# A MoE block's overflow table behind its first pair, its output bias as one stacked product, its last sums on GpSimd

## The chip, the cores and the metric

One core of one Trainium2 chip. The metric is the device time of one launch in microseconds (us), and a lower one is better. The kernel before took 1461.4 us (median of 3 runs, 1461.2 to 1462.32).

## The reference, cut to what matters

One layer of a streaming encoder on 512 tokens of width 1024: two attention groups, a cross-attention over 256 memory rows, and a mixture of experts in which each token goes to 4 of 32 experts. All in float32. The change lies in the experts and in the last norm:

```python
logits = hf @ w_router + b_router
top_vals, top_idx = top_k(logits, 4)
gates = softmax(top_vals)
def expert_block(xb, e):
    gu = xb @ w_gu[e] + b_gu[e]                    # 1024 -> 2048
    gate, lin = minimum(gu[:, :1024], 7), clip(gu[:, 1024:], -7, 7)
    act = (lin + 1) * (gate * sigmoid(1.702 * gate))
    return act @ w_down[e] + b_down[e]             # 1024 -> 1024
x = x + sum over a token's picks of gate * expert_block(...)
y = rmsnorm(x, g_final)
```

Over all tokens the term of b_down is a product of its own: the gates by expert (512 x 32) times b_down (32 x 1024).

## The kernel before, in words

Five engines run programs of their own and meet at semaphores: TensorE (PE), VectorE (DVE), ScalarE (ACT), GpSimd (POOL) and SyncE (SP), whose queue issues the large transfers. Attention and the router take the first 435 us; from there on the kernel is a loop over **items**. An item is one expert with up to 64 of its tokens (up to 80 for the 16 fullest experts). There are 32 items here, numbers 0 to 31, since no expert has more tokens than its item holds. Were there more, up to 32 **overflow** items would follow; a table says which token sits in which of their slots. The kernel always builds that table, and here it comes out empty.

For each item, 12 MB of weights come from HBM: four chunks of w_gu of 2 MB (`load_gu`, L615 of the page) and four chunks of w_down of 1 MB (`load_down`, L618). They go into six ring slots, so a chunk is loaded only when the product that read its place before is done: SP waits for `s_gused` or `s_dused`, in program order. PE multiplies the gate and linear halves (`gate_lin`, L1186 and L1194), turns them by transposes (L1245, L1250), multiplies by w_down (`down`, L1262 and L1271), and adds the rows back to their tokens by products with a 0/1 matrix (`spread`, L1154), with the rows split into two rounded parts (y_hi, y_lo). ACT copies and takes the sigmoid; DVE adds biases, clamps, multiplies (`activate`), prepares the 0/1 matrix (`slot_tokens`, L2386) and adds spread tiles to X (`add_tile`, L2411). POOL gathers each item's rows of x from HBM (`rows_in`, L2599 and L2602) and adds the rows that an item holds beyond 64 to a scratch tensor in HBM, acc_dram (`rows_add`).

On every engine, items 0 and 1 are written out; then a loop of 14 rounds takes two items each (`pair(i)`: products of items 2i and 2i+1, down products of items 2i-1 and 2i); the last two items are written out again. The overflow table stands before the loop. PE's part is 16 products into bank 4 (L1309) between item 1's gate and item 0's down product. `overflow_out` is DVE's: nine small instructions that carry bank 4 into the slot table and raise `s_overdone`. PE waits for `s_overdone` ahead of its loop, POOL ahead of its fourth gather.

At the end, `spread_bias` (L1165) adds gates times b_down to each of four token tiles, as plain float32 products with K = 128, of which 96 rows are zero. SP loads the last item's four w_down chunks (L669), the four tiles of acc_dram between the second and third of them (L667). DVE adds these four to X (L2486), then the last item's rows (`add_last`, L2499), and applies the final norm (`final_rows`, L2504) with g_final, which SP loads at the loop's start (L637).

Of the kernel before, what the change touches and what calls it, by code (L numbers as in the profile page):

```python
# [15 lines left out]
P = 128  # L16
T = 512
# [143 lines left out]
def build(nc, x, mem, g_mix, w_in, w_gla_gate, b_gla_gate, g_gla_head, w_out, g_mem_q, g_mem_kv,  # L161
# [6 lines left out]
    with ExitStack() as ctx:  # L168
# [3 lines left out]
        def sem(name):  # L172
# [16 lines left out]
        VGb = sb("VGb", [P, 2048])  # L189
        RGb = sb("RGb", [P, 2048])  # L190
        STb = sb("STb", [P, 2048])
        q_at = nc.sbuf_base
# [61 lines left out]
        neg_v0 = QGb[:, 968:972]  # L254
        pad_row = QGb[:, 972:973]
        neg_slot = QGb[:, 973:974]
        b_rt = QGb[:, 976:1008]
# [7 lines left out]
        gates_T = STb[P - E:P, 1536:2048]  # L265
        bias_rows = H[P - E:P, 6:8, :].rearrange("p a b -> p (a b)")
        no_rows = H[0:P - E, 6:8, :].rearrange("p a b -> p (a b)")
        no_gates = STb[0:P - E, 1536:2048]

# [20 lines left out]
        oh_over = RGb[:, 1536:2048].rearrange("p (n e) -> p n e", n=16)  # L290
        over_slot = RGb[:, 0:16 * C].rearrange("p (n c) -> p n c", n=16)

# [13 lines left out]
        x_rows = H[0:C, 0:2, :].rearrange("p a b -> p (a b)")  # L306
        y_extra = H[0:C - CS, 2:4, :].rearrange("p a b -> p (a b)")
        g_fin = H[:, 4:6, :].rearrange("p a b -> p (a b)")
        fl = MIX[:, :, :].rearrange("p a b -> p (a b)")
        xs = [fl[:, KT * CP * n:KT * CP * (n + 1)].rearrange("p (k c) -> p k c", k=KT) for n in range(2)]  # L310
        over_rhs = fl[:, 2 * KT * CP:2 * KT * CP + 16 * 3 * MORE].rearrange("p (n c) -> p n c", n=16)
        gl_rows = [A[:, 0:1536], VGb[:, 0:1536]]
# [5 lines left out]
        sums_at_end = [gu_half for s in (4, 5) for gu_half in (ring[:, s, 0:D], ring[:, s, 2 * D:3 * D])]  # L318
        bias_gates = STb[:, 1536:2048]
        bias_rhs = H[:, 6:8, :].rearrange("p a b -> p (a b)")  # L320

# [25 lines left out]
                                for name, at in (("y_hi", v_at), ("y_lo", v_at + 4096),  # L347
                                                 ("slot_tok", mix_at + 4 * 1536))]


# [24 lines left out]
        s_bd = sem("b_down_loaded")  # L375
        s_gfin = sem("g_final_loaded")
        s_w = [sem(f"ring_slot_loaded_{s}") for s in range(6)]
        s_chi = sem("chunk_hi_ready")
# [206 lines left out]
        def _(sp):  # L585
# [50 lines left out]
            sp.dma_start(bias_rows, b_down[0]).then_inc(s_bd, 16)  # L636
            sp.dma_start(g_fin, g_final.rearrange("(a d) -> a d", a=1).broadcast_to([P, D])).then_inc(s_gfin, 16)  # L637
            for c in range(4):
# [18 lines left out]
            with sp.Fori(1, pairs + 1) as i:  # L657
# [3 lines left out]
                load_item_down(2 * i, item(2 * i))  # L661
            d = item(2 * pairs + 1)
            for c in range(4):
# [5 lines left out]
                sp.dma_start(last_down_w(c), down_rows(d, c)).then_inc(s_m[4 + c], 16)  # L669
            for n, (i, a, b) in enumerate(FINAL):  # L670
                sp.wait_ge(s_fout, n + 1)
                sp.dma_start(out[0, i * P:(i + 1) * P, a:b], xn[:, i, a:b]).then_inc(s_out, 16)
# [4 lines left out]
        def _(pe):  # L677
# [520 lines left out]
            def gate_lin(t, b, big, more=True, spreads=False, bias=False, extras=None):  # L1198
                if isinstance(t, int) and t == 0:
                    pe.wait_ge(s_xhalf, 1)  # L1200
                else:
                    pe.wait_ge(s_xs, t + 1)
                for c in range(4):

                    def rows_complete():
                        if isinstance(t, int) and t == 0 and c == 0:
                            pe.wait_ge(s_xs, t + 1)

                    def before_last():
                        if not spreads:  # L1210
                            return
                        if c == 0 and big:
                            pe.wait_ge(s_yrow, extras)
                        if c == 1:
                            pe.wait_ge(s_oh, t - 1)
                            pe.wait_ge(s_ylo, t - 1)
                            if bias:
                                pe.wait_ge(s_bd, 16)
# [87 lines left out]
            x_transpose(2, 0, False)  # L1306
            pe.wait_ge(s_over, 1)
            for n in range(16):
                last = mm(psum[0:C, SET[0][1], 0:3 * MORE], lhsT=over_slot[:, n, :], rhs=over_rhs[:, n, :],  # L1309
                          start=n == 0, stop=n == 15)  # L1310
# [26 lines left out]

            with pe.Fori(1, pairs) as i:
                pair(i)
# [407 lines left out]
        def _(dve):  # L1747
# [466 lines left out]
            def gates_out():  # L2214
                wait_filled(dve, ("tgate",))
                took(("tgate",), gates_of(bank(("tgate",))[:, 0:E], dst))
                wait_filled(dve, ("gatesT",))
                took(("gatesT",), v.tensor_copy(gates_T, bank(("gatesT",))[P - E:P, :]))

# [201 lines left out]
            xT_out(0, 0, True)  # L2421
            v.memset(no_rows, 0.0)
            ch.link(v.memset(no_gates, 0.0))
            gates_out()
# [43 lines left out]

            with dve.Fori(1, pairs) as i:
                pair(i)  # L2470
# [11 lines left out]
            y_out(t, 0, False)  # L2482
            for i in range(TT):
                dve.wait_ge(s_x[i], 48)
                dve.wait_ge(s_radd, 2 * t + 1)
                v.tensor_tensor(X[:, i, :], X[:, i, :], sums_at_end[i], ALU.add).then_inc(s_radd, 1)  # L2486
            for half in range(2):
# [3 lines left out]
                                       y_hi[at, half, :].bitcast(F32), ALU.mult, ALU.subtract).then_inc(s_ylo, 1)  # L2491
            dve.wait_ge(s_radd, 2 * t + 5)
# [25 lines left out]
        def _(pool):  # L2518
# [121 lines left out]
            rows_add(pairs, column(2 * pairs - 1))  # L2640
            pool.wait_ge(s_scat, 16 * pairs + 16)


# [30 lines left out]
```

## Time and profile before

| what | value |
|---|---|
| median of 3 runs | 1461.4 us |
| the profiled execution, its span | 1462.58 us, 1460.8 us |
| PE busy | 1436.3 us (98%) |
| DVE, ACT, POOL busy | 604.9, 329.7, 90.5 us |
| DMA in the loop (slices from 440 us on) | 9 tenths busy or more, 362 to 416 GB/s |
| chain that ended last | PE 84%, DMA 13% |
| granted TensorE clock, mean | 0.998 |

The page divides the span into 40 slices and gives the busy share of each engine; the chain is followed back from the last instruction. A matmul's end is modelled in the profile, so a busy PE says little by itself. What counts is which wait ended last: where the chain names PE pieces one after another, PE sets the pace, and where it names a weight load, the DMA queue does.

### The profile page before, as it was taken

Reading aid. Unit: us, or ns where it says so; the run is one execution under the profiler, and the core shown is the slowest. Engines: PE = TensorE matmul, PEld = TensorE weight load, DVE = VectorE, ACT = ScalarE, POOL = GpSimd, SP = SyncE. Lnnn points to the kernel's source line nnn. Section 1 sums busy time; section 2 is a strip of 40 time slices with the busy share of each in tenths; the row PEclk is TensorE's granted clock in tenths of the full one; section 3 lists DMA queues with packets and bytes.
Section 4 is the critical chain, followed back from the end, with each engine's and each line's share of the span. In section 5 each row is a group of like instructions: output and inputs, shape, how many; then the busy total and the mean of one; then the engine's idle time right before and its main releaser. Section 6 shows DMA issues by size and latency. Waiting matters only on the chain.

```text
span 1460.8 us, 21715 instructions
## 1 busy us (share of the span) xinstructions
PE 1436.3 (98%) x8480; PEld 733.5 (50%) x8480; DVE 604.9 (41%) x1041; ACT 329.7 (23%) x478; POOL 90.5 (6%) x194
## 2 busy tenths in 40 slices
PE   9999999999999999999999999999999999999997
PEld 7878788888893433333333333333333333333333
DVE  4443665447256323343233333323343233334327
ACT  6164776336130101011010110100111010101113
POOL 0011110000000000000000000000000000000000
PEclk9999999999999999999999999999999999999999
DMA  9011153323549999999999999999999999999995
GB/s 351 5 59 59 58 202 116 131 104 116 222 150 362 369 403 390 412 397 408 408 408 408 396 409 406 405 408 401 410 407 410 407 408 410 400 410 407 409 415 226
DMA packets 96411, 463.15 MB, mean 317 GB/s; under 512 B 8369, under 2 KB 8402, under 8 KB 63602
## 3 DMA queue, kind: packets, MB, share of 16 engines
q1 hardware_dynamic: 91442, 451.92, 78.1%
q0 software_dynamic: 3328, 9.44, 2.3%
q10 hardware_dynamic: 1600, 1.21, 0.3%
q8 instruction: 29, 0.48, 0.1%
q14 instruction: 12, 0.10, 0.0%
HBM read 456.26 MB, written 7.34 MB: 317 GB/s over the span
## 4 chain that ended last, share of the span: by engine, by line
PE 84%; DMA 13%; DVE 1%; SPq 1%; ACT 1%; issue 0%; DVEq 0%; ACTq 0%
PE psum L1186 25%; PE psum L694 18%; DMA ring<-in_w_gu 13%; PE psum L1262 12%; PE psum L1194 8%; PE psum L1154 4%; PE psum L1271 3%; PE psum L1245 2%; PE psum L920 2%; PE psum L878 2%; PE psum L734 2%; PE psum L1145 1%; PE psum L1031 1%; PE psum L866 1%; PE psum L891 1%; PE psum L1165 0%
## 5 line engine op out<-in xcount | busy, mean ns | idle before, releaser
L1186 PE MATMUL psum<-ring,MIX 128*64 128x512 f32 x2048 | 458.9, 596 | 6.4 <-DMA ring<-in_w_gu 6.0
L1186 PEld LDWEIGHTS psum<-ring,MIX 128*64 128x64 f32 x2048 | 140.8, 137 | 293.4 <-issue 288.3
L2411 DVE TENSOR_TENSOR X<-X,psum 128x1024 f32<-128x1024 f32 x60 | 73.3, 1221 | 262.5 <-PE psum L1154 245.1
L694 PE MATMUL psum<-ring_split,H_hi 128*128 128x512 f32 (+1 forms) x448 | 131.0, 377 | 0.3 <-DVE VGb L1874 0.3
L1262 PE MATMUL psum<-ring,RGb 128*64 128x512 f32 x512 | 120.0, 601 | 0.0
L1194 PE MATMUL psum<-ring,MIX 128*32 128x512 f32 x1024 | 119.4, 597 | 0.0
L1262 PE MATMUL psum<-ring,A 128*64 128x512 f32 x512 | 117.6, 599 | 0.3 <-DVE X L2411 0.3
L1709 ACT ACTIVATE y_hi<-psum,KDb 64x512 fp32r<-64x512 f32 x62 | 42.4, 684 | 296.4 <-PE psum L1262 296.0
L2398 DVE TENSOR_SCALAR H<-psum,KDb 16x256 f32<-16x256 f32 x64 | 30.6, 478 | 162.0 <-PE psum L1262 161.3
L694 PEld LDWEIGHTS psum<-ring_split,H_hi 128*128 128x128 f32 x448 | 81.3, 188 | 15.3 <-DVE VGb L1874 0.6
L1695 ACT ACTIVATE VGb<-psum 128x1024 f32<-128x1024 f32 x16 | 16.4, 1026 | 297.8 <-PE psum L1186 297.8
L1771 DVE TENSOR_TENSOR ring_split<-ring,ring_split 128x2048 fp32r<-128x2048 f32 x30 | 67.5, 2287 | 33.1 <-ACT ring_split L1418 32.8
L2405 DVE SCALAR_TENSOR_TENSOR y_lo<-psum,KDb,y_hi 64x512 fp32r<-64x512 f32 x62 | 46.5, 750 | 78.1 <-ACT y_hi L1709 77.1
L694 PE MATMUL psum<-H_hi,ring_split 128*128 128x512 f32 x224 | 70.1, 390 | 0.0
L1194 PEld LDWEIGHTS psum<-ring,MIX 128*32 128x32 f32 x1024 | 28.5, 109 | 80.2 <-issue 77.6
L1262 PEld LDWEIGHTS psum<-ring,A 128*64 128x64 f32 x512 | 33.6, 136 | 63.1 <-issue 52.8
L1262 PEld LDWEIGHTS psum<-ring,RGb 128*64 128x64 f32 x512 | 32.7, 136 | 61.1 <-issue 59.9
L1418 ACT ACTIVATE ring_split<-ring 128x2048 fp32r<-128x2048 f32 x30 | 55.9, 1913 | 26.6 <-DMA ring<-in_w_mv 11.7
L1271 PE MATMUL psum<-ring,RGb 128*32 128x256 f32 x960 | 58.0, 382 | 0.0
L1154 PE MATMUL psum<-y_hi,slot_tok 128*128 128x512 f32 x128 | 56.9, 445 | 0.0
L1695 ACT ACTIVATE A<-psum 128x1024 f32<-128x1024 f32 x16 | 16.4, 1024 | 177.2 <-PE psum L1186 177.2
L2334 DVE TENSOR_TENSOR MIX<-psum,gcols 128x320 f32<-128x320 f32 x32 | 14.2, 486 | 96.0 <-PE psum L1145 96.0
(356 smaller groups left out, 1706.1 us busy)
## 6 DMA issues: line engine op xcount, KB each, us to landing
ring<-in_w_gu SPq DMA_DIRECT2D x128, 2048.0 KB, 22.1
ring<-in_w_down SPq DMA_DIRECT2D x128, 1024.0 KB, 21.4
ring<-in_w_in SPq DMA_DIRECT2D x4, 2048.0 KB, 8.6
ring<-in_w_out SPq DMA_DIRECT2D x2, 2048.0 KB, 7.7
ring<-in_w_mk SPq DMA_DIRECT2D x2, 2048.0 KB, 7.8
ring<-in_w_mv SPq DMA_DIRECT2D x2, 2048.0 KB, 8.1
ring<-in_w_mq SPq DMA_DIRECT2D x2, 2048.0 KB, 7.8
ring<-in_w_mo SPq DMA_DIRECT2D x2, 2048.0 KB, 8.1
```

Source lines behind the costliest of these rows:

```text
L694: ins = mm(dst, lhsT=lhs(a, k), rhs=rhs(b, k), start=n == 0 and j == 0, stop=n == KT - 1 and j == 2)
L1154: last = mm(psum[:, bank, :], lhsT=slot_tok[:, half, i * P:(i + 1) * P], rhs=y[:, half, :], start=term == 0, stop=stop and term == 1)
L1186: last = mm(psum[h:h + CS, SET[b][u], :], lhsT=xs[b][:, k, 0:CS], rhs=gu_w(c)[:, k2, a:a + 512], start=k == 0, stop=k == KT - 1)
L1194: last = mm(psum[CX * q:CX * q + CX, SET[b][2], :], lhsT=xs[b][:, k, CS:CP], rhs=gu_w(c)[:, k2, q * 512:q * 512 + 512], start=k == 0, stop ...
L1262: last = mm(psum[h:h + CS, to, :], lhsT=act_m[:, f % 4, f // 4, :], rhs=w[:, k2, half * 512:half * 512 + 512], start=f == 0, stop=f == KT - 1)
L1271: last = mm(psum[CX * q:CX * q + CX, to, 0:256], lhsT=act_x[:, f % 4, f // 4, :], rhs=down_w(c)[:, k2, q * 256:q * 256 + 256], start=f == ...
L1418: go(chunk_part(name, 0)[:, 4 * u:4 * u + 4, :], slot(s)[:, 4 * u:4 * u + 4, :], ACT.Copy).then_inc(s_chi, 1)
L1695: ins = go(gl_rows[b][:, 0:1024].rearrange("p (a b) -> p a b", a=2), psum[:, BANK[b]:BANK[b] + 2, :], ACT.Copy)
L1709: ins = go(y_hi[at, h if b == 0 else 1 - h, :], psum[at, to, :], ACT.Copy, scale=gate_col[b][at, :])
L1771: v.tensor_tensor(chunk_part(name, 1)[:, ks, :], slot(s)[:, ks, :], chunk_part(name, 0)[:, ks, :].bitcast(F32), ALU.subtract)\
L2405: ins = v.scalar_tensor_tensor(y_lo[at, half, :], psum[at, bank, :], gate_col[b][at, :], y_hi[at, half, :].bitcast(F32), ALU.mult, ALU.sub ...
L2411: v.tensor_tensor(X[:, i, :], X[:, i, :], psum[:, 6:8, :].rearrange("p a b -> p (a b)"), ALU.add)\
```

## The change

1. **The table moves.** On PE, DVE and POOL the first pair of the loop is written out, the loop starts at 2, and the overflow table's work stands between the two. The products themselves stay the same.
2. **The bias becomes one rounded product.** The K = 128 rows that were 96 zeros and 32 values now hold 32 zeros and three stacked parts: rounded gates with rounded b_down, the gates' remainder with rounded b_down, rounded gates with b_down's remainder. The operands are of the type float32r, as y_hi and y_lo are. DVE makes the parts (`bias_parts`, and two instructions more in `gates_out`).
3. **GpSimd adds the sums.** The four additions of acc_dram's tiles go from DVE to POOL, behind its last scatter; `add_last` waits for them (`s_sums`).
4. **The last loads change order.** Tiles 2 and 3 of acc_dram come behind the last two w_down chunks, and g_final behind these, into a ring slot.

```diff
@@ sync
             sp.dma_start(bias_rows, b_down[0]).then_inc(s_bd, 16)
-            sp.dma_start(g_fin, g_final...broadcast_to([P, D])).then_inc(s_gfin, 16)
...
             for c in range(4):
                 if c == 2:
                     sp.wait_ge(s_scat, 16 * pairs + 16)
-                    for i in range(TT):
-                        sp.dma_start(sums_at_end[i], acc_dram[i * P:(i + 1) * P, :]).then_inc(s_x[i], 16)
+                    load_sums(0)
+                    load_sums(1)
                 sp.wait_ge(s_gused, 8 * pairs + 4 + c + 1)
                 sp.dma_start(last_down_w(c), down_rows(d, c)).then_inc(s_m[4 + c], 16)
+            load_sums(2)
+            load_sums(3)
+            sp.dma_start(g_fin, g_final...broadcast_to([P, D])).then_inc(s_gfin, 16)
@@ tensor
             x_transpose(2, 0, False)
-            pe.wait_ge(s_over, 1)
-            for n in range(16):
-                last = mm(psum[0:C, SET[0][1], 0:3 * MORE], lhsT=over_slot[:, n, :], rhs=over_rhs[:, n, :], ...)
-            last.then_inc(s_overt, 1)
+            def overflow_table():
+                (the same five lines)
             wait_emptied(pe, ("tgate",))
...
             rows_transpose(1, 1, True)
-            pe.wait_ge(s_overdone, 1)
...
-            with pe.Fori(1, pairs) as i:
+            pair(1)
+            overflow_table()
+            pe.wait_ge(s_overdone, 1)
+            with pe.Fori(2, pairs) as i:
                 pair(i)
@@ vector
+            def bias_parts():
+                dve.wait_ge(s_bd, 16)
+                ch.link(v.tensor_copy(bias_rhs[3 * E:P, :], bias_rows))
+                v.tensor_copy(bias_rhs[E:2 * E, :], bias_rows)
+                v.tensor_copy(bias_rhs[2 * E:3 * E, :], bias_rows)
+                v.tensor_tensor(bias_rhs[3 * E:P, :], bias_rows, bias_rhs[3 * E:P, :].bitcast(F32), ALU.subtract)\
+                    .then_inc(s_bias, 1)
...
             overflow_picks()
+            bias_parts()
             overflow_rows()
             xT_out(2, 0, False)
-            overflow_out()
...
-            with dve.Fori(1, pairs) as i:
+            pair(1)
+            overflow_out()
+            with dve.Fori(2, pairs) as i:
                 pair(i)
...
-            for i in range(TT):
-                dve.wait_ge(s_x[i], 48)
-                dve.wait_ge(s_radd, 2 * t + 1)
-                v.tensor_tensor(X[:, i, :], X[:, i, :], sums_at_end[i], ALU.add).then_inc(s_radd, 1)
...
             def add_last(n):
+                dve.wait_ge(s_sums, i + 1)
                 dve.wait_ge(s_lastp, n + 1)
@@ gpsimd
-            pool.wait_ge(s_overdone, 1)
             rows_in(3, column(3), C)
             rows_add(0, 0)
             rows_in(4, column(4), CS)
             rows_add(1, 1)
+            pool.wait_ge(s_overdone, 1)
...
             pool.wait_ge(s_scat, 16 * pairs + 16)
+            for i in range(TT):
+                pool.wait_ge(s_x[i], 48)
+                pool.wait_ge(s_radd, 4 * pairs + 1)
+                g.tensor_tensor(X[:, i, :], X[:, i, :], sums_at_end[i], ALU.add).then_inc(s_sums, 1)
```

How PE's program runs before, from the end of item 1's gate products to item 0's down products (MIX holds an item's rows, ring the weights; what stands in brackets is waited for):

```order
L1186 MATMUL psum<-ring,MIX 64x512 x8
L1145 MATMUL psum<-ident,H 128x64 x8
L1309 MATMUL psum<-MIX,RGb 80x96 [waits overflow_onehots_ready]
L1309 MATMUL psum<-MIX,RGb 80x96 x15
L1262 MATMUL psum<-ring,A 64x512 [waits item_chunk_loaded_0,bank_emptied_by_dve]
L1262 MATMUL psum<-ring,A 64x512 x3
L1271 MATMUL psum<-ring,A 32x256 x8
```

PE's program in the change, from the end of the first pair (item 3's transposes) to the loop's first gate products (item 4):

```order
L1251 MATMUL psum<-ident,VGb 128x128 x3
L1256 MATMUL psum<-ident,VGb 128x128 x4
L1251 MATMUL psum<-ident,VGb 128x128 x4
L1317 MATMUL psum<-MIX,H 80x96 [waits overflow_onehots_ready]
L1317 MATMUL psum<-MIX,H 80x96 x15
L1349 UNCONDITIONAL_BRANCH [waits overflow_rows_in_table]
L1349 ISA
L1233 ISA [waits item_xT_ready]
L1192 MATMUL psum<-ring,MIX 64x512 [waits item_chunk_loaded_4]
```

The 16 table products, and the wait for the table's rows (`s_overdone`), now stand between item 3's transposes and item 4's products.

DVE's program in the change at the same place, the end of item 3's `activate` and what follows:

```order
L2404 TENSOR_TENSOR RGb<-RGb,STb 128x768 [waits item_gate_sigmoid_ready,item_dve_step]
L2405 SCALAR_TENSOR_TENSOR RGb<-RGb 128x768 [waits item_dve_step]
L2410 TENSOR_SCALAR slot_tok<-VGb,KDb 64x512 x4
L2196 TENSOR_SCALAR KDb<-psum,KDb 80x32 [waits overflow_table_filled]
L2197 TENSOR_TENSOR KDb<-KDb,psum 80x32 [waits dve_step]
L2198 TENSOR_TENSOR KDb<-KDb,psum 80x32
L2327 CAST KDb<-KDb 16x32 [waits dve_step]
L2211 COPY slot_table<-KDb 64x32 x2
L2215 COPY slot_table<-psum 64x32 x2
L2216 COPY slot_table<-psum 16x32
L2495 UNCONDITIONAL_BRANCH [waits dve_step]
```

The instructions of `overflow_out` (L2196 to L2216), which before ran in a pause of DVE, now come behind item 3's `activate` and the four 0/1 matrices.

## Rows read from the trace of the kernel before

**Rows 1.** Chain that ended last, later part: start us, us, what.
```profile
937.62 23.03 DMA ring<-in_w_gu
...
1242.80 5.30 PE psum L1262 x24
...
1369.40 5.30 PE psum L1262 x24
...
1383.42 23.60 DMA ring<-in_w_gu
```

**Rows 2.** Timeline of PE: start us, us, engine line op out<-in [idle before <-releaser].
```profile
484.06 2.87 PE L1309 MATMUL psum<-MIX,RGb 128*80 128x96 f32 x32
...
499.36 13.95 PE L1186 MATMUL psum<-ring,MIX 128*64 128x512 f32 x64
...
561.42 13.95 PE L1186 MATMUL psum<-ring,MIX 128*64 128x512 f32 x64
```

**Rows 3.** Timeline of DVE, from item 2's rows to the end of the first pair.
```profile
484.17 0.69 DVE L2340 TENSOR_TENSOR MIX<-psum,gcols 128x512 f32<-128x512 f32 x1 [8.67 <-PE psum L1145]
486.96 0.30 DVE L2185 TENSOR_SCALAR KDb<-psum,QGb 80x32 f32<-80x32 f32 x1 [2.11 <-PE psum L1309]
...
489.11 0.17 DVE L2351 COPY KDb<-bguT 128x16 f32<-128x16 f32 x1
...
568.74 1.99 DVE L2386 TENSOR_SCALAR slot_tok<-VGb,KDb 64x512 fp32r<-64x512 f32 x4
```

**Rows 4.** SP's loads around 560 us: durations ns, issue times, time to landing.
```profile
L618 SPq DMA_DIRECT2D ring<-in_w_down x1: 372/372/372, 560.2 to 560.2; - x1
...
DMA to landing us min/median/max: 11.8/11.8/11.8
...
L615 SPq DMA_DIRECT2D ring<-in_w_gu x1: 372/372/372, 565.3 to 565.3; - x1
...
DMA to landing us min/median/max: 11.7/11.7/11.7
```

**Rows 5.** The same view, w_gu loads into a dry queue: windows 369.0:369.4, then 467.7:468.0.
```profile
DMA to landing us min/median/max: 7.4/7.4/7.4
...
DMA to landing us min/median/max: 9.2/9.2/9.2
```

**Rows 6.** Timeline of PE at both ends; last, a window's busy times, PEclk, DMA.
```profile
1.10 5.08 PE L705 MATMUL psum<-ones 128*128 128x128 f32 x28 [1.10 <-POOL ones L2521]
...
1445.02 2.05 PE L1369 MATMUL psum<-ident,ones 128*128 128x128 f32 x16
...
1450.36 0.39 PE L1154 MATMUL psum<-y_lo,slot_tok 128*128 128x512 f32 x1
...
1455.40:1460.80 5.40, 0.00 (x0) 0.00 (x0) 2.19 (x3) 0.63 (x4) 0.00 (x0) 0.50 0.74 291
```

**Rows 7.** Timeline of PE in the last items.
```profile
1411.68 1.88 PE L1165 MATMUL psum<-H,STb 128*128 128x512 f32 x4
...
1438.00 7.09 PE L1262 MATMUL psum<-ring,RGb 128*64 128x512 f32 x32
```

**Rows 8.** SP's last loads: fourth sum, then last w_down chunk, as in rows 4.
```profile
L667 SPq DMA_DIRECT2D ring<-acc_scratch x1: 1211/1211/1211, 1422.0 to 1422.0; - x1
...
DMA to landing us min/median/max: 15.4/15.4/15.4
...
L669 SPq DMA_DIRECT2D ring<-in_w_down x1: 2150/2150/2150, 1424.6 to 1424.6; - x1
...
DMA to landing us min/median/max: 17.8/17.8/17.8
```

**Rows 9.** Timeline of DVE at the end.
```profile
1441.35 4.63 DVE L2486 TENSOR_TENSOR X<-X,ring 128x1024 f32<-128x1024 f32 x4
...
1447.67 3.67 DVE L2499 TENSOR_TENSOR X<-X,psum 128x512 f32<-128x512 f32 x6
```

**Rows 10.** Groups of POOL by form: xcount | busy us, mean ns | idle before, releasers.
```profile
L2548 POOL TENSOR_SCALAR_AFFINE_SELECT ring<-ring 128x128 f32<-128x128 f32 x64 | 21.9, 379 | 172.6 <-DVE ring L1825 142.2 <-ACT ring L1517 30.4
```

More of the change, by code:

```diff
@@ L190, in build @@
         RGb = sb("RGb", [P, 2048])
+        st_at = nc.sbuf_base
         STb = sb("STb", [P, 2048])
@@ L254, in build @@
         neg_v0 = QGb[:, 968:972]
-        pad_row = QGb[:, 972:973]
-        neg_slot = QGb[:, 973:974]
+        pad_row = KDb[:, 1000:1001]
+        neg_slot = KDb[:, 1001:1002]
         b_rt = QGb[:, 976:1008]
@@ L264, in build @@
         gate_e = VSb[:, 896:1024].rearrange("p (i e) -> p i e", i=TT)
[L265 to L268, printed above, removed]
+        bias_rows = H[P - E:P, 2:4, :].rearrange("p a b -> p (a b)")
         sums = [QGb[:, 320 + 48 * b:368 + 48 * b] for b in range(2)]
@@ L290, in build @@
         oh_over = RGb[:, 1536:2048].rearrange("p (n e) -> p n e", n=16)
-        over_slot = RGb[:, 0:16 * C].rearrange("p (n c) -> p n c", n=16)
+        over_slot = H[:, 3:6, :].rearrange("p a b -> p (a b)")[:, 0:16 * C].rearrange("p (n c) -> p n c", n=16)
         acc_f = KDb[0:C, COLS:2 * COLS]
@@ L306, in build @@
         x_rows = H[0:C, 0:2, :].rearrange("p a b -> p (a b)")
-        y_extra = H[0:C - CS, 2:4, :].rearrange("p a b -> p (a b)")
-        g_fin = H[:, 4:6, :].rearrange("p a b -> p (a b)")
+        y_extra = QGb[0:C - CS, :]
+        g_fin = ring[:, 2, 0:D]
         fl = MIX[:, :, :].rearrange("p a b -> p (a b)")
         xs = [fl[:, KT * CP * n:KT * CP * (n + 1)].rearrange("p (k c) -> p k c", k=KT) for n in range(2)]
-        over_rhs = fl[:, 2 * KT * CP:2 * KT * CP + 16 * 3 * MORE].rearrange("p (n c) -> p n c", n=16)
+        over_rhs = fl[:, KT * T - 16 * 3 * MORE:KT * T].rearrange("p (n c) -> p n c", n=16)
         gl_rows = [A[:, 0:1536], VGb[:, 0:1536]]
@@ L348, in build @@
                                                  ("slot_tok", mix_at + 4 * 1536))]
+        bias_rhs = nc.alloc_sbuf_tensor_at("bias_rhs", [P, D], F32R, offset=h_at + 4 * 6 * T)
+        bias_gates = nc.alloc_sbuf_tensor_at("bias_gates", [P, T], F32R, offset=st_at + 4 * 1536)
         psum = ctx.enter_context(nc.psum_tensor("psum", [P, 8, 512], F32))
@@ L376, in build @@
         s_gfin = sem("g_final_loaded")
+        s_bias = sem("bias_parts_ready")
+        s_sums = sem("extra_sums_added")
         s_w = [sem(f"ring_slot_loaded_{s}") for s in range(6)]
@@ L636, in _ @@
             sp.dma_start(bias_rows, b_down[0]).then_inc(s_bd, 16)
-            sp.dma_start(g_fin, g_final.rearrange("(a d) -> a d", a=1).broadcast_to([P, D])).then_inc(s_gfin, 16)
             for c in range(4):
@@ L662, in _, with load_sums @@
             d = item(2 * pairs + 1)
+            def load_sums(i):
+                sp.dma_start(sums_at_end[i], acc_dram[i * P:(i + 1) * P, :]).then_inc(s_x[i], 16)
             for c in range(4):
@@ L665, in _ @@
                     sp.wait_ge(s_scat, 16 * pairs + 16)
-                    for i in range(TT):
-                        sp.dma_start(sums_at_end[i], acc_dram[i * P:(i + 1) * P, :]).then_inc(s_x[i], 16)
+                    load_sums(0)
+                    load_sums(1)
                 sp.wait_ge(s_gused, 8 * pairs + 4 + c + 1)
                 sp.dma_start(last_down_w(c), down_rows(d, c)).then_inc(s_m[4 + c], 16)
+            load_sums(2)
+            load_sums(3)
+            sp.dma_start(g_fin, g_final.rearrange("(a d) -> a d", a=1).broadcast_to([P, D])).then_inc(s_gfin, 16)
             for n, (i, a, b) in enumerate(FINAL):
@@ L1217, in before_last @@
                             if bias:
-                                pe.wait_ge(s_bd, 16)
+                                pe.wait_ge(s_bias, 1)
                         if c >= 1:
@@ L1306, in _ @@
             x_transpose(2, 0, False)
-            pe.wait_ge(s_over, 1)
-            for n in range(16):
-                last = mm(psum[0:C, SET[0][1], 0:3 * MORE], lhsT=over_slot[:, n, :], rhs=over_rhs[:, n, :],
-                          start=n == 0, stop=n == 15)
-            last.then_inc(s_overt, 1)
+            def overflow_table():
+                pe.wait_ge(s_over, 1)
+                for n in range(16):
+                    last = mm(psum[0:C, SET[0][1], 0:3 * MORE], lhsT=over_slot[:, n, :], rhs=over_rhs[:, n, :],
+                              start=n == 0, stop=n == 15)
+                last.then_inc(s_overt, 1)
             wait_emptied(pe, ("tgate",))
@@ L2217, in gates_out @@
                 wait_filled(dve, ("gatesT",))
-                took(("gatesT",), v.tensor_copy(gates_T, bank(("gatesT",))[P - E:P, :]))
+                turned = bank(("gatesT",))[P - E:P, :]
+                v.tensor_copy(bias_gates[E:2 * E, :], turned)
+                ch.link(v.tensor_copy(bias_gates[3 * E:P, :], turned))
+                took(("gatesT",), v.tensor_tensor(bias_gates[2 * E:3 * E, :], turned,
+                                                  bias_gates[3 * E:P, :].bitcast(F32), ALU.subtract))
+            def bias_parts():
[5 more added lines that the diff above has]
+                    .then_inc(s_bias, 1)
             def overflow():
@@ L2421, in _ @@
             xT_out(0, 0, True)
-            v.memset(no_rows, 0.0)
-            ch.link(v.memset(no_gates, 0.0))
+            v.memset(bias_rhs[0:E, :].bitcast(F32), 0.0)
+            v.memset(bias_gates[0:E, :].bitcast(F32), 0.0)
             gates_out()
```

3 lines of the change are left out of this document (removed).

## The prediction

> **What bounds the kernel now.** I read the chain that ended last first, then the pace of PE and the landings of the weight loads in the loop, then both ends of the loop. The chain is made of PE pieces up to 937.6 us; there it meets the first weight load, and further ones follow until 1383.42 + 23.60 = 1407.0 us [rows 1]. A round of two items took PE 62.06 us at the start (499.36 to 561.42) [rows 2], and 63.30 us late (1242.80 to 1369.40, two rounds) [rows 1]. So PE runs 1.24 us per round faster than the queue, starts the loop behind it, and catches up after some six rounds. From there on the end is the last load's landing plus what PE and DVE do behind it. Loads still queue behind each other all through the loop: a w_gu load issued at 565.3 us lands 11.7 us later [rows 4], against 7.4 us into a dry queue [rows 5]. A moment in which the queue is dry is therefore paid at the end, although PE looks like the bound there.
>
> **Part 1, the table.** What goes: PE's 16 products at 484.06 us; item 0's down products follow 2.80 us earlier, and with them the first pair, which ends at 558.6 us and no longer at 561.42 [rows 2]. Nothing else held PE there. SP's w_down loads follow PE, and POOL's fourth gather, freed from s_overdone, goes out 5 to 6 us earlier: both move loads ahead, and both gains are lost below.
>
> What comes: PE does the 16 products (2.80 us) from 558.6 to 561.4 us, then waits for s_overdone, with the whole loop queued behind it. DVE isn't there yet. At the end of a pair it is still in item 3's activate, and ends the 0/1 matrices at 568.74 + 1.99 = 570.73 us [rows 3], 2.8 us earlier in the change: 567.9. Only then comes overflow_out, from its first instruction at 486.96 to the next step's at 489.11, 2.15 us [rows 3]: before, DVE did it in a pause; now PE waits for it. PE starts item 4 at 567.9 + 2.15 = 570.1 us, which is **8.7 us later than before** (561.42).
>
> After such a pause PE may run at the lower of its two clock levels. The last product of the run starts at 1450.36 us and takes 0.39; in the window from 1455.40 on, 4.7 us later, the granted clock is 0.50, 1.2 GHz [rows 6]. At the very start, 28 passes of 128x128 took 5.08 us where 16 take 2.05 at full clock, so 28 would take 3.59: 1.5 us lost until the clock is up [rows 6]. I take these 1.5 us. Bounds: nothing, if the clock stays; 3.5 us, if all of the first chunk (13.95 / 4 [rows 2]) takes twice as long.
>
> The Trainium skill says the same in "TensorE: Matmul & The Clock Gate", section "Why this matters for your kernels": gaps between bursts of products make the clock fall to the half rate. The trace agrees only behind its last product (0.50), since PE had no long gap before; by the rule the sum stands, without it it would be 1.5 us less.
>
> Now SP. Its next load, item 5's first w_gu chunk, waits for item 4's first chunk on PE: issued at 565.3 us before [rows 4], at 565.3 + 8.7 + 1.5 = 575.5 now. The load ahead, the last w_down chunk, landed at 560.2 + 11.8 = 572.0 us [rows 4], and lands no later now. So the queue runs dry, and a load into a dry queue lands after 7.4 us, or after 9.2 in the loop, with a gather beside it [rows 5]. The second is the nearer row, but there the load ahead still took 2 us; I take 8.6. Landing: 584.1 us, where it was 577.0 [rows 4]: **7.1 us later**. Bounds: 565.3 + 8.7 + 7.4 gives 581.4, 4.4 us; 565.3 + 8.7 + 3.5 + 9.2 gives 586.7, 9.7 us. All later loads stand in the queue behind this one. PE is behind the queue by some 7.7 us at 561 us (1.24 us in each of the 6.2 rounds to 937.6); it is 10.2 us later and the queue 7.1, so 10.8 us or nine rounds until they meet again, near 1130 us: before the end, so the 7.1 us reach the end in full.
>
> POOL now waits for s_overdone ahead of the gather for item 5, so that comes at some 572 us. PE asks for it at item 4's fourth chunk, 570.1 + 3 x 3.5 = 580.6 us at the earliest; a gather needs less than these 8 us unless the queue holds it. I cost it at nothing; without cover it would add to PE, not to the queue.
>
> **Part 2, the bias.** DVE's new work, two copies of 32 x 512 and four instructions on 32 x 1024 elements, at about 1 us each by the add of 1.16 us below, lies ahead of its wait of 8.67 us for item 2's rows at 484.17 [rows 3]. If that pause were used up, item 2 would start late. On PE, each of four bias products takes 1.88 us [rows 7]; two rounded ones take at most 2 x 0.39 [rows 6]. PE gains at least 4 x 1.1 = 4.4 us behind the last w_gu load. How much of it is left is for the last w_down load to say.
>
> **Part 4, the last loads.** PE's last products end at 1438.00 + 7.09 = 1445.09 us, the fourth chunk taking 7.09 / 4 = 1.77, from 1443.3 [rows 7]. Its weights landed at 1424.6 + 17.8 = 1442.4, only 0.9 us ahead. The fourth sum landed at 1422.0 + 15.4 = 1437.4 [rows 8]: two 1 MB chunks took 5.0 us, and so two 0.5 MB sums 2.5. With these moved behind, the last chunk lands at 1439.9. PE, 4.4 us earlier, would be there at 1438.9 and waits: it ends at 1439.9 + 0.05 + 1.77 = 1441.7, **3.4 us earlier**, set by the load. Bounds: 2.5 (the load's own gain) to 4.4 (PE's). The move of g_final out of the loop's start gains nothing: the queue ran dry behind it anyhow (the load with 9.2 us [rows 5]). At the end it lands at about 1444, before the first norm row needs it at 1444.3 + 3.67 = 1448.0 [rows 9].
>
> **Part 3, the sums.** DVE's four additions took 4.63 us, 1.16 each, from 1441.35 [rows 9], while PE was still busy; their going gains at most 0.1 us. On POOL no addition is in the trace. Bounds: DVE's 1.16 us, and 8 times POOL's 0.379 us for 128 x 128 [rows 10], 3.0. The third and fourth sums land at about 1441.2 and 1442.4, so at 3.0 us the additions end at 1444.2 and 1447.2. The first add_last comes at 1447.67 - 3.4 = 1444.3, the fifth (tile 2) at 1446.7, the seventh (tile 3) after 1448.0 [rows 9]. Both in time: nothing gained, nothing lost.
>
> The Trainium skill's "GPSIMD Engine Reference", section 3.1, speaks against the move: elementwise work is twice as slow there (an addition of 2048 float32 elements 4497 ns). Half of that, an estimate of 2.2 us, lies between the bounds and would change nothing here.
>
> **Sum.** 7.1 - 3.4 = 3.7 us longer. On the profiled execution (1462.58 us, span 1460.8) that is 1466.3; the median of the runs stands 1.2 us below it, so I forecast **1465.1 us** on 1461.4. A measurement of this kernel tells 0.2% from no change, 2.9 us.
>
> **Rivals.**
> - *The stall costs little.* The clock stays up and the dry queue answers in 7.4 us: 4.4 - 3.4, or 1.0 us longer, 1462.4. For it: no gap of PE in the loop shows a fall. Against it: 8.7 us is more than the 4.7 after which the clock was at half. 0.24, no change.
> - *The queue makes up for the stall, and the kernel gets faster.* If the loads could run faster than 63.30 us per round, the queue would catch up in the rounds that PE paces, and only the end's 3.4 us would count: 1458.0. It turns on whether a round of loads can be had in under 62.06 us. For it: PE pieces alone make the chain up to 937.6. Against it: the time to landing is 11.7 us near 565 us, and the queue was never dry in those rounds. 0.12, faster.
> - *GpSimd becomes the bound.* From 3.4 us per addition on, the fourth sum ends after 1448.0. At twice the upper bound, 6.0 us, it ends at 1453.2, 5.2 us late: 1470.3. 0.04, slower.
> - My forecast, slower by 2.9 to 7 us, has 0.60.
>
> So faster 0.12, same 0.24, slower 0.64. The range: bounds of the sum are 4.4 - 4.4 = 0 and 9.7 - 2.5 = 7.2 us, 1461.4 to 1468.6; with a little for the spread of runs 1460.8 to 1469.2. It leaves out the faster case, GpSimd's, and a remainder.
>
> **What would show it.** In the profile after: a gap of PE of about 8.7 us between the 16 table products and item 4's first chunk, ended by DVE; the clock below 1.00 behind it; the first w_gu load after it landing about 7 us later than at 577.0; the last item's second w_gu chunk landing near 1414 us (1407.0 before); bias passes below 0.4 us; PE ending 3.4 us closer to the last w_gu load than before. It is wrong if that gap is under 3 us, if later landings come back to their old times, or if add_last waits for POOL.

## The result, and the profile after

| | before | the change |
|---|---|---|
| median of the runs, us | 1461.66 (1461.2 to 1463.43, 5 runs) | 1469.89 (1468.45 to 1470.19, 5 runs) |
| the profiled execution, its span, us | 1462.58, 1460.8 | 1470.14, 1468.4 |
| ratio, 95% interval | 1 | 1.0047 (1.0036 to 1.0059) |

The change is slower by 8.2 us in the medians and by 6.9 by the ratio, where 3.7 were forecast. Its median of 1469.89 us lies 0.7 us above the range; the ratio on the forecast's 1461.4 us gives 1468.3, inside it. A second comparison, on the chip of the third group of experiments, gave 1468.88 against 1462.88 us: 6.0 us slower, 1.0041 (1.0026 to 1.0057). The two intervals overlap.

The page of the changed kernel: the sum of busy times, then DMA use by slices of 36.7 us (tenths, then GB/s).

```profile
PE 1434.4 (98%) x8472; PEld 733.3 (50%) x8472; DVE 606.8 (41%) x1043; ACT 329.8 (22%) x478; POOL 100.1 (7%) x198
...
DMA  9011153333549997999999999999999999999996
GB/s 350 4 58 58 58 201 115 124 110 116 221 151 346 397 406 287 402 392 409 404 408 408 402 413 399 409 403 408 409 399 410 408 408 408 400 411 406 409 415 274
```

PE still reads 98%. The trouble shows in one digit: slice 16 (550 to 587 us) moved 287 GB/s, and all its neighbours about 400.

PE's timeline around that place, in the changed kernel:

```profile
560.54 2.80 PE L1317 MATMUL psum<-MIX,H 128*80 128x96 f32 x32
572.36 15.36 PE L1192 MATMUL psum<-ring,MIX 128*64 128x512 f32 x64 [9.02 <-DVEq L2330]
```

Item 4 starts at 572.36 us, after a gap of 9.02 us that DVE ends; before, it followed without one [rows 2]. What DVE does in that gap:

```profile
567.95 1.99 DVE L2410 TENSOR_SCALAR slot_tok<-VGb,KDb 64x512 fp32r<-64x512 f32 x4
569.98 0.31 DVE L2196 TENSOR_SCALAR KDb<-psum,KDb 80x32 f32<-80x32 f32 x1
...
571.75 0.21 DVE L2216 COPY slot_table<-psum 16x32 f32<-16x32 f32 x1
```

It finishes item 3's `activate` and 0/1 matrices, and only then carries the table out. Five stretches of that profile follow; the fields are busy times of PE, PEld, DVE, ACT and POOL, then the granted clock, the DMA share and GB/s:

```profile
125.00:131.50 6.50, 6.40 (x45) 5.71 (x44) 1.29 (x2) 3.35 (x7) 2.06 (x8) 1.00 0.00 0
131.50:134.90 3.40, 3.40 (x10) 2.63 (x9) 0.00 (x0) 0.00 (x0) 0.00 (x0) 0.50 0.00 0
...
563.30:572.30 9.00, 0.04 (x1) 0.00 (x0) 8.20 (x23) 0.84 (x1) 0.00 (x0) 0.78 0.46 186
572.30:575.20 2.90, 2.84 (x8) 1.02 (x10) 0.00 (x0) 0.00 (x0) 0.75 (x2) 0.50 0.00 0
575.20:580.00 4.80, 4.80 (x24) 1.59 (x23) 0.00 (x0) 0.00 (x0) 0.44 (x1) 1.00 0.53 119
```

Behind the gap PE runs 2.9 us at 0.50 (1.2 GHz), and in those 2.9 us the DMA engines move nothing at all. This is the dry queue: the last load ahead of it landed at 569.48 us, the next was issued at 577.61, and for these 8.1 us no weight load was under way. The same stretch in the change (what still moves is a gather of POOL) and before:

```profile
569.50:577.60 8.10, 5.24 (x18) 1.75 (x20) 2.20 (x10) 0.00 (x0) 1.19 (x2) 0.65 0.12 35
```

```profile
569.50:577.60 8.10, 8.10 (x44) 2.83 (x40) 2.08 (x5) 1.02 (x1) 0.50 (x2) 1.00 1.02 423
```

The first two rows of the five show another fall of the clock, in attention, where PE's program is that of before; ahead of it PE reads busy for 6.40 of 6.50 us. Behind it PE is 1.6 us later than before, and item 2's transposes come 2.0 us later in this profile (485.41 us, 483.42 before).

The first weight load behind the gap:

```profile
L615 SPq DMA_DIRECT2D ring<-in_w_gu x1: 373/373/373, 577.6 to 577.6; - x1
...
DMA to landing us min/median/max: 7.4/7.4/7.4
```

It lands at 585.04 us, 8.1 later than before [rows 4]; the next three land 8.8, 9.5 and 9.5 later. The chain that ended last:

```profile
1063.55 5.30 PE psum L1268 x24
1074.09 23.44 DMA ring<-in_w_gu
...
1433.00 17.67 DMA ring<-in_w_down
```

PE sets the pace up to 1070 us instead of 937 [rows 1], then the loads do, up to the very last w_down chunk. The last item's second w_gu load lands at 1417.76 us, 10.7 later than before [rows 1]:

```profile
L615 SPq DMA_DIRECT2D ring<-in_w_gu x1: 2227/2227/2227, 1394.4 to 1394.4; - x1
...
DMA to landing us min/median/max: 23.4/23.4/23.4
```

PE behind it:

```profile
1422.42 0.62 PE L1171 MATMUL psum<-bias_rhs,bias_gates 128*128 128x512 f32 x2
...
1448.21 1.94 PE L1268 MATMUL psum<-ring,RGb 128*64 128x512 f32 x8 [0.83 <-DMA ring<-in_w_down]
...
1450.71 1.94 PE L1268 MATMUL psum<-ring,RGb 128*64 128x512 f32 x8 [0.56 <-DMA ring<-in_w_down]
```

A tile's bias product takes 0.62 us instead of 1.88 [rows 7], and PE's last products wait for their weights. They end at 1452.65, where they ended at 1445.09: of the 10.7 us the end gives 3.2 back. GpSimd's additions, and DVE beside them:

```profile
1444.65 5.06 POOL L2666 TENSOR_TENSOR X<-X,ring 128x1024 f32<-128x1024 f32 x2 [27.01 <-DMA ring<-acc_scratch]
1451.99 4.71 POOL L2666 TENSOR_TENSOR X<-X,ring 128x1024 f32<-128x1024 f32 x2 [2.28 <-DMA ring<-acc_scratch]
```

```profile
1443.51 3.99 DVE L2410 TENSOR_SCALAR slot_tok<-VGb,KDb 64x512 fp32r<-64x512 f32 x4
...
1455.20 3.67 DVE L2520 TENSOR_TENSOR X<-X,psum 128x512 f32<-128x512 f32 x6 [0.26 <-PE psum L1160]
```

An addition takes 2.4 to 2.5 us and `add_last` waits for PE, not for POOL. But DVE's 0/1 matrices took 3.99 us where they take 1.99 elsewhere [rows 3].

### The profile page after: what moved, and what is told of

Same layout as the page of the kernel before. It is cut to its first block, busy times and chain, and to the rows that moved or that the text cites. A ratio compares the mean times of both kernels' runs of the same rounds, so it can differ in the third digit from the quotient of the medians.

```text
span 1468.4 us, 21673 instructions
## 1 busy us (share of the span) xinstructions
PE 1434.4 (98%) x8472; PEld 733.3 (50%) x8472; DVE 606.8 (41%) x1043; ACT 329.8 (22%) x478; POOL 100.1 (7%) x198
## 4 chain that ended last, share of the span: by engine, by line
PE 83%; DMA 11%; SPq 2%; DVE 2%; issue 1%; ACT 1%; DVEq 0%; ACTq 0%
PE psum L1192 25%; PE psum L700 18%; PE psum L1268 12%; DMA ring<-in_w_gu 9%; PE psum L1200 8%; PE psum L1160 4%; PE psum L1277 3%; PE psum L926 2%; PE psum L884 2%; PE psum L740 2%; PE psum L1251 1%; SPq L618 1%; DMA ring<-in_w_down 1%; PE psum L1151 1%; PE psum L1037 1%; PE psum L872 1%
## 5 line engine op out<-in xcount | busy, mean ns | idle before, releaser
L2422 DVE TENSOR_SCALAR QGb<-psum,KDb 16x256 f32<-16x256 f32 x64 | 30.6, 478 | 163.5 <-PE psum L1268 162.8
L1200 PEld LDWEIGHTS psum<-ring,MIX 128*32 128x32 f32 x1024 | 28.5, 109 | 80.2 <-issue 78.3
L1429 ACT ACTIVATE ring_split<-ring 128x2048 fp32r<-128x2048 f32 x30 | 55.9, 1913 | 26.8 <-DMA ring<-in_w_mv 12.1
```

Source lines behind the costliest of these rows:

```text
L1200: last = mm(psum[CX * q:CX * q + CX, SET[b][2], :], lhsT=xs[b][:, k, CS:CP], rhs=gu_w(c)[:, k2, q * 512:q * 512 + 512], start=k == 0, stop ...
L1429: go(chunk_part(name, 0)[:, 4 * u:4 * u + 4, :], slot(s)[:, 4 * u:4 * u + 4, :], ACT.Copy).then_inc(s_chi, 1)
```

## The experiments

Twelve runs in three groups of four, each group on one chip with the kernel before beside it.

**First group: which part costs, and is it the wait?** (the kernel before: 1463.23 us, 19 runs)

The table in its old place, all else of the change kept:

```diff
+            overflow_table()
             wait_emptied(pe, ("tgate",))
...
             rows_transpose(1, 1, True)
+            pe.wait_ge(s_overdone, 1)
...
             pair(1)
-            overflow_table()
-            pe.wait_ge(s_overdone, 1)
```

with DVE's `overflow_out` and POOL's wait back likewise.

> The change with its overflow table back in the old place on PE, DVE and POOL; the first pair stays written out, and the rounded bias, GpSimd's sums and the late loads stay. Theory (PE's wait for DVE behind the first pair lets the load queue run dry, and the end gives 3.2 us back): no gap of PE over 2 us near 560 us, the last item's second w_gu chunk lands near 1407 us as before, 1458.4 us or 3.2 us under the kernel before. Rival (what is slower is the written-out pair, or the 2 us by which the stage before the experts came later in the profile of the change): still 1460.5 us or more, and item 2's transposes again 2 us later than at 483.4.

Measured: 1459.61 us (11 runs), ratio 0.9979 (0.997 to 0.9988), 3.6 us under the kernel before. Taken together, everything but the table's new place is a gain.

The table's new place alone (with the late g_final): the bias in float32, the sums on DVE, their loads in the old order.

> The table behind the written-out first pair, with its buffers and with g_final's load at the end, but plain float32 bias products, DVE's sums and all four sums loaded ahead of the third w_down chunk, as before. Theory: the stall in full, without what the end gives back: 3.2 us above the change, 1473 us, PE's gap of 9 us near 563. Rival (the end's parts cost time themselves, and the stall little): 1468 us or less.

Measured: 1472.25 us (5 runs), ratio 1.006 (1.0047 to 1.0074). The whole loss is here, and more than the change lost in all.

The table where the change has it, but in a bank that PE doesn't need at once, so that PE needn't wait:

```diff
-                    last = mm(psum[0:C, SET[0][1], 0:3 * MORE], lhsT=over_slot[:, n, :], ...
+                    last = mm(psum[0:C, R[0], 0:3 * MORE], lhsT=over_slot[:, n, :], ...
...
             pair(1)
+            pe.wait_ge(s_radd, 5)
             overflow_table()
-            pe.wait_ge(s_overdone, 1)
             with pe.Fori(2, pairs) as i:
@@ in item 5's gate products, ahead of the first spread
+                            if not isinstance(t, int):
+                                pe.wait_ge(s_overdone, 1)
```

`overflow_out` reads bank 6, and POOL waits for s_overdone one round later.

> The change with the table in the same place behind the first pair, but into a bank that is not needed until item 5's rows are spread, so PE waits for DVE's overflow_out only there, and GpSimd one round later. Theory: PE's gap of 9 us goes and the clock stays up; PE is where it was before at 561 us while the queue is up to 2 us ahead: 1456.5 us, and 1458.4 if that lead of the queue is lost. Rival (the place itself costs, not the wait): 1464 us or more.

Measured: 1458.87 us (9 runs), ratio 0.9973 (0.9963 to 0.9983). Its PE timeline:

```profile
558.50 2.80 PE L1319 MATMUL psum<-MIX,H 128*80 128x96 f32 x32
561.23 13.95 PE L1192 MATMUL psum<-ring,MIX 128*64 128x512 f32 x64
```

Same place, same products, no gap, no fall of the clock: the wait was the loss, not the place. It beats both kernels. Beside the version with the table in its old place (1459.61 us) it is 0.7 us faster, and the two intervals overlap: without the wait, the move itself brings nothing that these runs can tell.

PE kept busy in the wait, so that only the clock differs:

```diff
+            pe.wait_ge(s_radd, 5)
+            for _ in range(32):
+                mm(psum[:, R[1], 0:P], lhsT=ones[:, :], rhs=ident[:, :], start=True, stop=True)
             pe.wait_ge(s_overdone, 1)
```

> The change with 32 dummy products of 128 x 128 (some 8.2 us) between the table and PE's wait. Theory: the wait stays, only the clock stays at 1.00 behind it; item 4's first chunk takes 3.5 us and not 4.9, and 1.4 us go: 1468.5 us beside 1469.9. Rival (the clock's fall costs more than its 1.4 us, since it brings the dry queue with it): 1465 us or less. Rival (the clock costs nothing): 1469.9.

Measured: 1468.47 us (5 runs), ratio 1.0038 (1.0025 to 1.0052). PE's timeline:

```profile
561.09 7.34 PE L1350 MATMUL psum<-ident,ones 128*128 128x128 f32 x64
570.27 13.95 PE L1192 MATMUL psum<-ring,MIX 128*64 128x512 f32 x64 [1.84 <-DVEq L2333]
```

The chunk group is back at 13.95 us, and the kernel is still 5.2 us slower than before: the clock is a small part. How small the runs don't tell, since 1.0038 lies inside both intervals of the change. The time without loads is the large part; here, too, no weight load was under way from 568.75 to 574.10 us.

**Second group: the wait-free version taken apart at its end** (the kernel before: 1462.44 us, 26 runs)

> The version of the run without the wait (table in bank 6, nothing of PE waiting for it) once more, as the base for the three runs beside it. If the loop is paced by the queue and nothing else hangs on this version, it comes 4.4 us under the kernel before again (ratio 0.997), and the last item's second w_gu load lands between 1405 and 1409 us. If its earlier time was chance, it comes within 1 us of the kernel before.

Measured: 1459.64 us (9 runs), ratio 0.9973 (0.9963 to 0.9983), as before. In this profile the clock falls at 132.3 us for 3.41 us, as in that of the change; in the first profile of the same version it doesn't. The last item's second w_gu load landed at 1407.3 us.

The base with the sums on DVE (the loop of four additions moved back into DVE's program):

> As the base, but DVE adds the four sums again. My theory: the adder does not matter, since the last w_down load sets the end and either engine is done before the rows that wait for it. GpSimd's four additions took 2.4 to 2.5 us each and ended 0.9 us before the fifth add_last wanted the fourth sum; DVE's at 1.16 us each end about 1.2 us after the fourth sum's landing at 1443.3. So within 0.5 us of the base, and the 0/1 matrices on DVE back at 1.99 us instead of 3.99. Rival one: GpSimd's slow additions, and DVE's 0/1 matrices taking twice as long beside them, hold the end back: 1 to 2 us faster than the base. Rival two: taking the sums off DVE was worth their 4.6 us: 1 us or more slower than the base.

Measured: 1460.14 us (11 runs), ratio 0.9985 (0.9975 to 0.9994); 0.5 us slower than the base in the medians, 1.8 by the ratios, with intervals that overlap: no gain, and no clear loss. The 0/1 matrices took 1.99 us again.

The base with `load_sums(2)` and `load_sums(3)` moved back ahead of the third w_down chunk:

> As the base, but all four sums are loaded ahead of the third w_down chunk again. My theory: PE's last products wait for the last w_down chunk (0.98 and 0.55 us of wait for the last two chunks in the run without the wait), so two 0.5 MB sums ahead of it cost their own time, 2.5 us: 2.5 us slower than the base, and PE's two waits grow to about 3.5 and 0.6 us. Rival: PE's own work sets the end there, and the waits are only its slack: less than 0.5 us slower.

Measured: 1462.44 us (11 runs), ratio 1.0 (0.999 to 1.001): 2.8 us slower than the base in the medians. PE's last products:

```profile
1440.54 1.94 PE L1268 MATMUL psum<-ring,RGb 128*64 128x512 f32 x8 [3.42 <-DMA ring<-in_w_down]
1443.03 1.94 PE L1268 MATMUL psum<-ring,RGb 128*64 128x512 f32 x8 [0.55 <-DMA ring<-in_w_down]
```

The wait grew as expected: the quick bias is worth nothing that shows while the sums stand ahead of the weights.

The base with the float32 bias (`bias_gates` and `bias_rhs` as plain float32 tiles with 96 zero rows, no `bias_parts`):

> As the base, but the bias is the plain float32 product again, 1.88 us a tile instead of 0.62. Four tiles are 5.0 us. The first tile's 1.26 us lie in a wait of 1.22 us for the next w_gu chunk; of the other three, 3.8 us, the waits for the last two w_down chunks (0.98 + 0.55) take up 1.5. My theory gives 2.2 us slower than the base, with no wait for a load left in PE's last products. Rival one: the loads alone set the end, the same time. Rival two: PE alone sets it, 5.0 us slower.

Measured: 1468.04 us (6 runs), ratio 1.003 (1.0018 to 1.0042): 8.4 us slower than the base, more than any of the three expected. PE, DVE and POOL of this run at the end:

```profile
1442.85 8.66 PE L1273 MATMUL psum<-ring,RGb 128*64 128x512 f32 x32 [2.86 <-DVE RGb L2397]
```

```profile
1436.79 1.98 DVE L2390 TENSOR_SCALAR RGb<-RGb 128x512 f32<-128x512 f32 x1
1438.69 0.68 DVE L2372 TENSOR_TENSOR RGb<-psum,KDb 128x512 f32<-128x512 f32 x1
1439.40 1.86 DVE L2394 TENSOR_SCALAR RGb<-RGb 128x512 f32<-128x512 f32 x1
...
1442.63 5.96 DVE L2402 TENSOR_SCALAR slot_tok<-VGb,KDb 64x512 fp32r<-64x512 f32 x4
```

```profile
1436.12 4.85 POOL L2660 TENSOR_TENSOR X<-X,ring 128x1024 f32<-128x1024 f32 x2 [27.30 <-DMA ring<-acc_scratch]
1443.41 4.88 POOL L2660 TENSOR_TENSOR X<-X,ring 128x1024 f32<-128x1024 f32 x2 [2.44 <-DMA ring<-acc_scratch]
```

PE, 5.1 us later here, has pushed DVE's `activate` under GpSimd's additions, and DVE's two clamps end only as an addition of GpSimd's does: the additions take 2.43 us each and so end at 1438.55 and 1440.97, the clamps at 1438.77 and 1441.26. PE waits 2.86 us for that and then runs at half clock for 3.41 us, in which its products take 8.66 us instead of 7.09 [rows 7]: 4.4 us together. The Trainium skill tells of this in "SBUF — State Buffer", section "Who interferes with whom": DVE and GpSimd share one pair of ports, the instruction that has it holds it to its end, and the other engine's blocks, where the DVE instruction is of a kind (tensor_scalar among them) that can take the second port. The rows agree, down to the TENSOR_TENSOR between the clamps, which reads one operand from psum and took its usual 0.68 us.

**Third group: the two theories tried elsewhere** (the kernel before: 1462.88 us, 21 runs)

A stall of the same length where the queue is deep; the wait-free version with

```diff
-            with pe.Fori(2, pairs) as i:
+            with pe.Fori(2, 9) as i:
+                pair(i)
+            pe.wait_ge(s_radd, 33)
+            for _ in range(40):
+                mm(psum[:, R[1], 0:P], lhsT=ones[:, :], rhs=ident[:, :], start=True, stop=True)
+            with pe.Fori(9, pairs) as i:
                 pair(i)
```

> The version without the wait, and 40 products of 128x128 more on PE (9.2 us by the 7.34 us that 32 took) once, between the eighth and the ninth round of the loop instead of behind the first pair. My theory: a stall of PE is paid only where it lets the load queue run dry. By the ninth round a w_gu load lands 22 to 24 us after its issue, so 9.2 us less leave the queue busy; PE itself is then 9.2 us late and regains 1.24 us in each of the five rounds left and in the last items, 6 to 7.5 us. So 2 to 3 us slower than the version without the wait, about 1461.5 where the kernel before takes 1462.5. Rival: PE is 98% busy, and any 9 us put on it are paid anywhere, as they were early in the loop: 9 us slower, about 1468.

Measured: 1460.15 us (11 runs), ratio 0.9983 (0.9974 to 0.9992): 0.5 to 1.3 us slower in the medians than the two measurements of the version without it, 1.5 by the ratios, with intervals that overlap. PE, and the first w_gu load behind:

```profile
995.43 9.10 PE L1355 MATMUL psum<-ident,ones 128*128 128x128 f32 x80
1004.46 13.95 PE L1192 MATMUL psum<-ring,MIX 128*64 128x512 f32 x64
```

```profile
L615 SPq DMA_DIRECT2D ring<-in_w_gu x1: 373/373/373, 1008.3 to 1008.3; - x1
...
DMA to landing us min/median/max: 12.1/12.1/12.1
```

9.1 us of PE cost about one, less than my 2 to 3. The load took 12.1 us to land instead of some 23: the queue's depth paid, and never ran out (the load ahead of it landed at 1015.4 us, 7.1 us after this one was issued); the last item's second w_gu load landed at 1406.8 us. The same length early in the loop had cost 9.6 us (kept warm, 1468.47, against 1458.87 without the wait).

> The version without the wait with the plain float32 bias, and with the four sums added by DVE. The run with the float32 bias and GpSimd's additions came 8.4 us slower than its base: PE waited 2.86 us for DVE, whose TENSOR_SCALARs took 1.98 and 1.86 us beside GpSimd's additions instead of 0.43. My theory: that is what GpSimd's additions cost when DVE's activate runs beside them, and the plain bias alone costs the rest. Without GpSimd's additions the TENSOR_SCALARs are back at 0.43 us, PE waits for nothing there, its clock stays up, and the kernel comes 2.2 to 3.2 us slower than the base, about 1462. Rival: the float32 product itself, or something else of the plain bias, costs the 8.4 us: 1468 again.

Measured: 1462.01 us (11 runs), ratio 0.9999 (0.999 to 1.0008), 2.4 us above the base of the second group in the medians, 3.8 by the ratios. DVE, then PE:

```profile
1435.11 0.43 DVE L2390 TENSOR_SCALAR RGb<-RGb 128x512 f32<-128x512 f32 x1
...
1437.97 1.98 DVE L2402 TENSOR_SCALAR slot_tok<-VGb,KDb 64x512 fp32r<-64x512 f32 x4
```

```profile
1438.18 7.09 PE L1273 MATMUL psum<-ring,RGb 128*64 128x512 f32 x32
```

No wait, no stretched clamp: the other 4.5 to 6 us of the float32 run came from GpSimd's additions. The trace of the float32 run shows 4.4 of them.

> The change itself once more, beside the experiments on their chip. 1.0047 times the kernel before again, 1.0036 to 1.0059. The profile tells whether the fall of the clock at 131.5 us, which cost 2 us upstream of the loop, belongs to the change: if it is chance, as two profiles of one and the same version suggest (one with it, one without), item 2's transposes come at 483.4 or at 485.4 us, and the PE gap of 9 us behind the first pair is there in either case.

Measured: 1468.88 us (4 runs), ratio 1.0041 (1.0026 to 1.0057); the gap is 9.02 us again, the clock again fell at 131.9 us, and item 2's transposes come at 484.7.

> The kernel before once more, for a second profile of it. In the first, the last item's second w_gu load landed at 1407.0 us and the loads of the queue-paced rounds ran 1 to 2 us ahead of those of all the other versions by the end. If that was this one execution, the load lands 1 to 2 us later here; if the loop of the changed kernel is slower by itself, it lands at 1407 again.

Measured: 1461.72 us (one run); the load landed at 1406.2 us, so the first profile of the kernel before was not ahead in the late rounds, and my suspicion was wrong. Nor is the changed loop slower by itself: in the eight experiments without the wait behind the first pair the load landed at 1405.2 to 1408.9 us. The first profile was late at 565 us: there the first w_gu load took 10.6 us in this second profile, and 11.7 in the first [rows 4].

The four w_gu loads of that place, first and last issue and the shortest and longest time to landing, which are the first's and the fourth's. The kernel before, twice:

```profile
L615 SPq DMA_DIRECT2D ring<-in_w_gu x4: 372/372/373, 565.3 to 575.5; - x4
...
DMA to landing us min/median/max: 11.7/15.3/18.2
```

```profile
L615 SPq DMA_DIRECT2D ring<-in_w_gu x4: 372/373/373, 565.4 to 575.7; - x4
...
DMA to landing us min/median/max: 10.6/13.7/16.8
```

The change, twice:

```profile
L615 SPq DMA_DIRECT2D ring<-in_w_gu x4: 373/373/373, 577.6 to 587.9; - x4
...
DMA to landing us min/median/max: 7.4/12.1/15.4
```

```profile
L615 SPq DMA_DIRECT2D ring<-in_w_gu x4: 372/373/373, 577.4 to 587.7; - x4
...
DMA to landing us min/median/max: 7.6/12.4/15.6
```

## Why the prediction was half right

The direction, the mechanism and every place were right; the size of the queue's loss was not.

- **PE's wait**, forecast 8.7 us: item 4 starts 10.94 us later than before, 2.0 of it from upstream, so 8.9. Right.
- **The clock**, forecast 1.5 us: 15.36 - 13.95 = 1.4, and 2.0 in the second profile (15.93). Right; the other rival level, no fall, did not happen in either profile of the change. With the clock kept up the kernel gained 0.4 to 1.3 us (1.0038 against 1.0041 and 1.0047), less than the intervals can tell.
- **SP's load**, forecast "7.1 us later": this is the step that failed, the term of the sum that was mis-sized. It took the landing of one load, 11.7 us before and 8.6 in a dry queue, and so let the dry queue give back 3.1 us. The first load gave more (11.7 - 7.4), but the next three took it away again. Counted from the first load's issue to the fourth's landing, four loads took 25.7 us in the change and 25.9 in its second profile; 28.5 in the first profile of before, but 27.1 in its second. Between the second profiles a dry queue gives back 1.2 us, not 3.1. All fourteen profiles say the same: 25.4 to 26.0 us in the four with the wait, 26.0 to 28.5 in the ten without, 25.7 and 27.0 in the mean. So the load's issue, 12.0 us later between the second profiles (1.1 upstream, 8.9 the wait, 2.0 the clock), became 10.9 at the fourth landing and 10.2 at the last item's second w_gu load. In the mean of the profiles with and without the wait that load lands at 1417.2 and 1407.0 us, 10.2 apart as well, where 7.1 were forecast (some 0.6 of it is upstream's, by the falls of the clock told below).
- **Paid in full at the end**: right. PE set the pace until 1070 us (forecast 1130), 350 us before the last w_gu loads land, and the loss stayed: 9.5 us at the fourth load, 10.7 at the last item's second w_gu load. That it is the queue's loss and not PE's, the later stall shows: the same 9 us cost one there, since the queue stayed busy and PE, which then set the pace up to 1395 us, regained the rest in rounds that the loads would have paced.
- **The end**, forecast 3.4 us back, set by the last w_down chunk: 3.2 in the profile, 3.6 when run without the table's move (3.1 by the ratio). Right; and each of the two parts alone (bias or order of loads) leaves the time at that of the kernel before.
- **GpSimd's additions**, forecast harmless between 1.16 and 3.0 us: 2.4 to 2.5 us, harmless in the change. What I did not price is that they hold DVE up while they run. In the change that hits only the 0/1 matrices, 2.0 us that nobody waits for.
- **Upstream**: the fall of the clock at 131.5 us was in no step. Item 2's transposes came 2.0 and 1.1 us later in the two profiles of the change. The fall is absent from both profiles of before, but it came and went between two profiles of one and the same version. Of all fourteen profiles it is in seven, and PE is 1.6 us later behind it in each of these. They are the seven in which the clock had first risen at 5.2 to 6.0 us into the execution; in the other seven it had risen at 4.5 to 4.8 or at 6.2 to 6.4. That speaks for chance in how an execution starts, and not for the change, but only two profiles of before are there to tell: whether the change makes it likelier stays open, and with it whether the first comparison's 8.2 us or the second's 6.0 is nearer.

With the second profiles the sum reads 10.2 - 3.1 = 7.1 us, the difference of their spans (1467.1 - 1460.0); the 3.1 is the difference of what is left of the two spans behind the last item's second w_gu load, so the two must agree. That is 3.4 more than forecast: 1.9 from the dry queue, 1.1 upstream, 0.7 from the wait and the clock, 0.3 at the end, less 0.7 that the later rounds gave back.

The rivals: the stall did not cost little, the queue did not make up for it (five rounds of loads near the end took 315.3 and 314.7 us in the two profiles of the change, 314.7 and 315.3 before), and GpSimd did not become the bound, though in one experiment it held up DVE and PE.

## What to carry to other kernels

A stall is priced by what it does to the load queue: nine microseconds of PE cost nine where the queue ran dry, and one where loads stood 20 us deep. So put a step that must wait where the queue is deep (the late stall kept PE busy; an idle wait there, which may cost the clock as well, was not run), or give its result a place that nobody needs yet, as the second bank here. And where two resources end together (PE's bias and the last weights), change both or none.

## What the runs showed of the hardware

- DVE's TENSOR_SCALARs on SBUF tiles ran 1.98 and 1.86 us instead of 0.43 beside GpSimd's additions, ending with them; work moved off DVE came back as a wait of DVE. I had priced GpSimd's additions by their own time alone.
- A queue that has run dry is quick for its first load only: 7.4 us for 2 MB, then 10.3, 13.8 and 15.4 us from issue to landing for the next three: they were issued 3.4 us apart and landed 5.0 to 6.9 apart.
- TensorE's clock fell to half for 3.41 us in attention in some executions of one program and not in others. PE read busy for 6.40 of the 6.50 us ahead of it; among that are 16 passes that move only 128x2 elements each (from 129.09 us, 1.95 us long). The fall went with when the clock had first risen (5.2 to 6.0 us into the execution), and cost 1.6 us each time.
